# A four-layer transformer kernel without its filler matmuls around the norms

**Trace summary.** The page is one execution under the profiler, slowest core; times in us unless marked ns, Lnnn a source line. Parts: engine busy times, 40 slices in busy tenths (PEclk is TensorE's granted clock), DMA queues, the critical chain, the costliest instruction groups (busy, mean ns, idle before and its releaser), DMA issues.

```text
span 3034.8 us, 37107 instructions
## 1 busy us (share of the span) xinstructions
PE 2863.6 (94%) x12854; PEld 2314.3 (76%) x12854; DVE 1318.5 (43%) x2014; ACT 735.8 (24%) x1665; POOL 1724.2 (57%) x1600
## 2 busy tenths in 40 slices
PE   5889999999999989999999997999998998899997
PEld 4767777788888777788887775788886787688886
DVE  6664444343320843433406775633304443543312
ACT  1024444221100234111103443211102455211101
POOL 5662332366666744666667562666664555476663
PEclk8887777899999968999999997999999999999999
DMA  3220000123222200223322110222222211132232
GB/s 110 93 72 1 0 0 0 35 83 97 91 96 97 82 2 24 83 95 97 98 94 76 49 63 7 80 93 97 96 92 69 62 64 37 56 104 91 96 97 69
DMA packets 58109, 208.54 MB, mean 69 GB/s; under 512 B 6496, under 2 KB 6752, under 8 KB 58016
## 3 DMA queue, kind: packets, MB, share of 16 engines
q1 hardware_dynamic: 57744, 206.88, 21.0%
q10 hardware_dynamic: 272, 0.39, 0.0%
HBM read 205.09 MB, written 2.16 MB: 68 GB/s over the span
## 4 chain that ended last, share of the span: by engine, by line
PE 87%; DVE 9%; ACT 1%; issue 1%; POOL 1%; DMA 0%; SPq 0%; DVEq 0%; ACTq 0%; POOLq 0%
PE PS L714 22%; PE PS L712 22%; PE PS L713 22%; PE PS L892 3%; PE PS L926 3%; PE PS L900 2%; PE PS L956 2%; PE PS L957 1%; PE PS L958 1%; PE PS L894 1%; PE PS L893 1%; DVE BLK L2010 1%; DVE PC L1924 1%; PE PS L731 1%; PE PS L1014 1%
## 5 line engine op out<-in xcount | busy, mean ns | idle before, releaser
L555 POOL TENSOR_TENSOR WL<-raw,WH 128x1024 fp32r<-128x1024 f32 x384 | 934.0, 2432 | 32.1
L712 PE MATMUL PS<-HH,WH 128*128 128x512 f32 x2304 | 915.3, 397 | 35.3 <-POOL HL L603 17.2
L714 PE MATMUL PS<-HH,WL 128*128 128x512 f32 x2304 | 923.3, 401 | 0.0
L713 PE MATMUL PS<-HL,WH 128*128 128x512 f32 x2304 | 912.4, 396 | 0.0
L712 PEld LDWEIGHTS PS<-HH,WH 128*128 128x128 f32 x2304 | 439.8, 191 | 143.6 <-POOL HL L603 13.5
L713 PEld LDWEIGHTS PS<-HL,WH 128*128 128x128 f32 x2304 | 439.0, 191 | 106.7 <-issue 0.2
L714 PEld LDWEIGHTS PS<-HH,WL 128*128 128x128 f32 x2304 | 438.0, 190 | 96.5
L552 POOL TENSOR_TENSOR WH<-raw,SC 128x32 fp32r<-128x32 f32 x384 | 113.5, 296 | 609.3 <-DMA raw<-stream 608.3
L553 POOL TENSOR_SCALAR WH<-raw 128x992 fp32r<-128x992 f32 x384 | 404.7, 1054 | 0.0
L712 PE MATMUL PS<-GH,WH 128*128 (+1 forms) x704 | 276.7, 393 | 0.0
L713 PE MATMUL PS<-GL,WH 128*128 (+1 forms) x704 | 275.3, 391 | 0.0
(11 more groups left out here) (277 smaller groups left out, 3857.0 us busy)
## 6 DMA issues: line engine op xcount, KB each, us to landing
raw<-stream SPq DMA_DIRECT2D x384, 512.0 KB, 3.5
X<-x SPq DMA_DIRECT2D x4, 512.0 KB, 5.0
out<-X SPq DMA_DIRECT2D x8, 256.0 KB, 2.0
PR<-params SPq DMA_DIRECT2D x1, 536.0 KB, 6.8
RC<-consts SPq DMA_DIRECT2D x1, 256.0 KB, 8.5
RS<-consts SPq DMA_DIRECT2D x1, 256.0 KB, 8.6
WK<-positions ACTq DMA_DIRECT2D x1, 256.0 KB, 3.1
MKL<-forget_rows ACTq DMA_DIRECT2D x16, 4.0 KB
```

Source lines behind the costliest of these rows:

```text
L555: pool.tensor_tensor(WL[:, w], raw[:, w], hi.bitcast(F32), ALU.subtract).then_inc(chunk_split, 1)
L712: pe.matmul(to, h, his[k], start=start and k == 0, stop=False)
L713: pe.matmul(to, h, los[k], start=False, stop=False)
L714: last = pe.matmul(to, l, his[k], start=False, stop=stop and k == n_k - 1)
```

**Old kernel.**

| | before |
|---|---|
| median of 3 runs | 3034.11 us (3032.68 to 3034.37) |
| the profiled execution's own time | 3036.68 us |
| its span in the profile | 3034.8 us |
| PE busy | 2863.6 us, 94% of the span |
| mean granted clock of PE | 0.931 of full speed |
| chain that ended last, PE's share | 87% |
| `keep_busy` | 270 matmuls, median 337 ns of one |

**Computes.**

```python
def first_block(x, ...):
    for i in range(DEPTH):                      # nsa, then swa
        h = rms_norm(x, norm_mix[i])
        x = x + mixer(h, ...)
        h = rms_norm(x, norm_ffn[i])
        x = x + conv_ffn(h, ...)
    return rms_norm(x, norm_final)

def second_block(x, ...):
    h = x
    for i in range(DEPTH):                      # diff, then fox
        y = attention(h, ...)
        h = layer_norm(DEEPNORM_ALPHA * h + y, ln1_g[i], ln1_b[i])
        f = conv_ffn_2(h, ...)
        h = layer_norm(DEEPNORM_ALPHA * h + f, ln2_g[i], ln2_b[i])
    return h
```

**Modification.** All calls of `keep_busy` and the function itself are taken out. Waits, sums and the spreading matmuls stay as they are and in their order.

```diff
-            def keep_busy(bank, n):
-                for _ in range(n):
-                    pe.matmul(PS[:, bank, 0:3 * P], IDR[:], MSK[:].rearrange("p a b -> p (a b)"), start=True, stop=True)
-
             def norm(k):
                 ln = NORMS[k][0] == "ln"
-                if k:
-                    pe.wait_ge(x_updated, KT * (k - 1) + 4)
-                    keep_busy(7, 12)
                 if ln:
                     pe.wait_ge(x_added, (KT - 1) * (k - 4))
                     sums(lambda b: PS[:, 4 + b, 1:2], WK[:, 5])
                 pe.wait_ge(added, (KT - 1) * (k + 1))
                 sums(lambda b: PS[:, 4 + b, 0:1], WK[:, 4]).then_inc(summed, 1)
-                if k:
-                    keep_busy(0, 6)
                 if ln:
                     pe.wait_ge(mean_diag, k - 4)
                     pe.matmul(PS[:, 2], ONE_F[:], WK[:, 0], start=True, stop=True).then_inc(means_ready, 1)
-                    keep_busy(0, 4)
                 pe.wait_ge(diag_ready, k + 1)
                 pe.matmul(PS[:, 3], ONE_F[:], WK[:, 5], start=True, stop=True).then_inc(scale_ready, 1)
-                if 0 < k < 8:
-                    keep_busy(0, 18 if ln else 12)
...
-                keep_busy(7, 8)
                 for t in range(8):
                     pe.wait_ge(post_diag, t + 1)
```

**Estimate beforehand.** PE was taken to bound the kernel. Projections at half clock 16 us, plus narrow sums and spreading matmuls 6, minus 5 for removed fillers, made 17 us slower: 3051 us, range 3040 to 3062.

**After the run.** Run time went up by 0.64%.

| | before | after |
|---|---|---|
| median | 3033.86 us (4 executions) | 3051.77 us (4 executions, 3049.66 to 3059.33) |
| ratio | 1 | 1.0064, 95% interval 1.0052 to 1.0076 |
| the profiled execution's own time | 3036.68 us | 3049.66 us |
| its span | 3034.8 us | 3047.8 us |
| mean granted clock of PE | 0.931 | 0.920 |

The kernel became slower by 17.9 us in the medians, 0.64%.

A forecast was written before the change was run, and what follows sets the result against it.

The forecast's parts named there:

- The mechanism: At the norms, fillers keep PE's clock up; without them PE idles some 10 us and following work starts at half clock.
- The projection at half clock: Projections behind norms 1 to 7 begin at half clock for 4 to 8 us each, losing 16 us in all.
- Narrow sums and spreading matmuls at half clock: In eight norms, these matmuls newly fall into the low clock, adding some 1 us each or less, 6 us in all.
- The fillers' own time on the path: In the norms and sub-norm, fillers delay real matmuls; removing them gives back 5 us in all.
- The rival: Behind norms, clock returns within first tiles while PE waits for DVE; only fillers' 5 us show, 3029 us; faster 0.07.

**Why the prediction was right, and where its terms were not.**

Forecast were 3051 us (3040 to 3062) and slower; 3051.77 was measured, 17.9 us over before.

The cause is PE's clock at the seams. With the fillers out, PE has little to do between the projections, for 10 to 12 us in the RMS norms (1 to 4) and 18 to 22 in the layer norms with a projection behind them (5 to 7), its granted clock falls to 0.50 (1.2 GHz), and what PE then has to do on the path takes about twice as long, until the clock comes back some microseconds into the projection. Behind norm 1 the clock was 1.00 from 628 us on before and 0.50 until about 633 after. Over the eight norms the seams (from the last projection matmul ahead of a norm to the 96th behind it, in norm 8 to the end) became 17.8 us longer in the two profiled executions (where nothing was changed at them they repeated to about 2 us), and the four feed-forward stretches between them kept their 342.76 us to 0.01. With all fillers in place, but of 32 columns in place of 384, PE was listed as busy for 8 us on end at norm 1, the clock was as low as without any, and the kernel was 13 us slower than before (7 to 19). So neither the order and the waits, which are the same, nor matmuls in PE's queue as such are what the wide fillers give.

The mechanism was right, but three terms of the sum were mis-sized. That the sum came out within 1 us is luck: the errors cancelled.

- The projection at half clock was forecast at 16 us for seven norms, from 4 to 8 us of low clock in each; 8.9 were measured. Behind the RMS norms the clock stayed low for 3.0 to 5.0 us, and the projection lost 1.4 to 2.4 us, 8.3 in all. In the layer norms it lost 0.3, -0.8 and 1.0. The clock was low there too, for 2.8 us of the projection behind norm 5 and 4.2 behind norm 7, but these projections had waits for tiles already before (22.95 us to the 96th matmul, for 21.95 behind norm 1), and part of what the half clock cost fell into them. The forecast took its 4 to 8 us from the compression stage, where PE worked at 0.50 from 69 to 77 us; until 73.8 the matmuls there had 128 columns, so that stretch was unlike the beginning of a projection.
- Narrow sums and spreading matmuls at half clock were forecast at 6 us; the two stretches ahead of the projection grew by 8.9 us, with what the missing fillers gave back already taken off. Norm 8, which has no projection behind it, lost 2.57 us: sixteen sums went from 1.95 to 3.57 us, and the last spreading matmul from 1.14 to 2.09. With norm 8's fillers out alone the same 2.57 came again.
- The fillers' own time on the path was forecast to give back 5 us. In norm 1 the projection was to start 0.7 us earlier, and did so by 0.27, with the spreading matmul ahead of it at 2.08 us for 1.78; in the sub-norm the gain was 0.8 to 1.7 us. About 2 us can be seen directly; what more there may be lies under the slower sums.

That both halves count was tested by itself. With only the fillers behind the spreading matmul the kernel took 3043.75 us, and with only those ahead of it 3039.55, each against 3036.37 with all. At the seams of one trace each that is 10.0 and 6.4 us lost of 17.8. So the fillers ahead are worth more, as the two medians, 4.2 us apart, also say. They come ahead of the sums, where the forecast saw the smaller part.

The rival (the clock returns while PE would wait for tiles anyway, and only the fillers' 5 us show, 3029 us) didn't come: behind norm 1 the clock returned 5.0 us after the projection's first matmul, and PE lost 2.4 us in them.

A low clock costs by the work that PE does under it, not by how long it lasts. Behind norm 1 PE worked without a break in the 5.0 us of low clock and lost 2.4 us; in norm 8 the clock was low for the last 25.2 us (12.1 before), PE was listed as busy for 7.7 of them, and 2.57 us were lost. By the mean granted clock (0.931 of 3034.8 us, 0.920 of 3047.8) the low time of the whole kernel grew by about 69 us, half of which would be 34; these two executions are 13.0 us apart, the medians 17.9. The Trainium skill, "TensorE: Matmul & The Clock Gate", section "HAM oscillation — how this bites in real kernels", prices a throttled time at half its length; here the measurement is about half of that or less, and it decides.

**What to carry to other kernels.**

Matmuls without a use can be worth their place where PE waits in a seam, and their worth is not in the row of their own time: compare, with and without, the starts of the last matmul ahead of the seam and of one well behind it. Look for what runs at the low clock on the path of the seam itself, reductions and broadcasts by matmul too, before the next stage's first matmuls. An idle time that appears where fillers stood is not a loss: here the projection's wait for its first tiles grew by 18.2 us. It grew by as much with only the fillers ahead of the spreading matmuls kept, and there the stretches from those matmuls to the projections became 0.7 us shorter in all.

**What the runs showed that was not expected.**

A PE listed as busy is not a PE at full clock: in the kernel with fillers of 32 columns it was busy 4.00 of 4.00 us in two neighbouring windows at 0.50. And the long stages repeat very exactly (each feed-forward stretch took 342.76 us, to 0.01, in all seven traces), while the attention stages do not: SWA, the second layer's attention, took 197 to 208 us, less the higher its mean granted clock (0.84 in the longest, 0.89 in the shortest). With the first part of the kernel unchanged it took 202.6, 202.7 and 207.7. So the clock, which makes the loss at the seams, also goes with the largest difference in the stages between them; what sets it in SWA was not tested. Executions of the kernel before ran from 3031 to 3042 us.
